# Gate and up biases of the experts in separate halves of TensorE's rows

### What does this kernel compute?

```python
def clamped_swiglu(gu):
    gate, lin = jnp.split(gu, 2, axis=-1)
    gate = jnp.minimum(gate, SWIGLU_LIMIT)
    lin = jnp.clip(lin, -SWIGLU_LIMIT, SWIGLU_LIMIT)
    return (lin + 1.0) * (gate * jax.nn.sigmoid(SWIGLU_ALPHA * gate))

def expert_block(args):
    xb, e = args                       # w_gu[e]: 1024 x 2048, b_gu[e]: 2048
    hid = clamped_swiglu(xb @ w_gu[e] + b_gu[e])
    return hid @ w_down[e] + b_down[e]
```

### What was edited?

`bgu` keeps the same 64 rows of biases, now as 128 rows of 1024: rows 0 to 31 upper and 32 to 63 lower parts of the gate half, rows 64 to 95 upper and 96 to 127 lower parts of the up half. Each of the four bias matmuls of a block takes 64 rows of `sel` and `bgu` in place of 128; gate and up alternate, so that the order of the banks is 0, 2, 1, 3. Loading, rounding and subtracting of the biases and the row numbers that `sel` is compared with follow the new layout.

```diff
--- before.py
+++ after.py
@@ -180,7 +180,7 @@
         wpart = [[view(parts, 2 * KD * TM + (2 * i + half) * 512, 512) for half in range(2)] for i in range(2)]
         assert 2 * KD * TM + 2048 <= STAGES * 2 * FF + 4 * KD * SLOTS
         vec_rows = view(ring, ROWS_AT + 3 * D, P, rows=32)
-        bgu_rows = view(misc, 0, 2 * FF, rows=2 * E)
+        bgu_rows = view(misc, 0, FF)
         slot_int = misc[:, 2 * FF:2 * FF + SLOTS].bitcast(I32)
 
         mixT = view(misc, 0, KD, T)
@@ -207,7 +207,7 @@
         ones_h = sb("ones_h", [P, P], BF16)
         vecT = sb("vecT", [P, 32])
         G_MIX, G_ATT, G_CONV, CONV_W, CONV_B = 0, 8, 12, 16, 28
-        bgu = sb("bgu", [P, 2 * FF], F32R)
+        bgu = sb("bgu", [P, FF], F32R)
         bgu_row = sb("bgu_row", [P, 1])
         bgu_past = view(misc, 2 * FF + SLOTS, 1)
         sel = sb("sel", [P, SLOTS], F32R)
@@ -396,8 +396,8 @@
                     sp_.wait_ge(w_used, last_unit(last_job({"cx": "k", "cc": "q", "cb": "cx"}[kind])) + 1)
                 sp_.dma_start(win[n], w_in[0, :, g * 512:(g + 1) * 512].rearrange("(k p) f -> p k f", p=P)).then_inc(win_in[n], 16)
                 if n == 1:
-                    for r in range(2):
-                        sp_.dma_start(bgu_rows[r * E:(r + 1) * E, :], b_gu[0]).then_inc(bgu_in, 16)
+                    for r in range(4):
+                        sp_.dma_start(bgu_rows[r * E:(r + 1) * E, :], b_gu[0, :, (r // 2) * FF:(r // 2 + 1) * FF]).then_inc(bgu_in, 16)
 
             sp_.wait_ge(w_used, len(w_units))
             sp_.dma_start(wo, w_out[0].rearrange("(k p) f -> p k f", p=P)).then_inc(wo_in, 16)
@@ -655,8 +655,10 @@
                 mm.then_inc(pair_used, step_of(it, g))
 
             def gate_and_up_biases():
-                for b in range(4):
-                    pe.matmul(banks[b][0:SLOTS, :], sel[:, :], bgu[:, b * 512:(b + 1) * 512], start=True, stop=False)
+                for b in range(2):
+                    for half in range(2):
+                        rows = slice(half * 2 * E, (half + 1) * 2 * E)
+                        pe.matmul(banks[2 * half + b][0:SLOTS, :], sel[rows, :], bgu[rows, b * 512:(b + 1) * 512], start=True, stop=False)
 
             def down_pair(it, j, low, skip=0):
                 g = GU_PAIRS + j
@@ -671,7 +673,7 @@
             pe.wait_ge(idx_copied, 1)
             pe.wait_ge(xs_in, 16)
             turn(xs, xs_turned)
-            pe.wait_ge(bgu_ready, 1)
+            pe.wait_ge(bgu_ready, 2)
             pe.wait_ge(xsT_hi, 1)
             pe.wait_ge(xsT_lo, 1)
             gate_and_up_biases()
@@ -767,8 +769,8 @@
             for t in range(2, len(HEAD_UNITS) + 2):
                 w_upper(t)
                 if t == len(HEAD_UNITS) // 2:
-                    act.wait_ge(bgu_in, 32)
-                    act.activation(bgu[0:2 * E, :], bgu_rows, ACT.Copy).then_inc(bgu_hi, 1)
+                    act.wait_ge(bgu_in, 64)
+                    act.activation(bgu[:, :], bgu_rows, ACT.Copy).then_inc(bgu_hi, 1)
                 for n in range(HEAD_JOBS):
                     if evac_by_act(n) and last_unit(n) == t - 2:
                         kind, c, h = jobs[n]
@@ -1033,10 +1035,11 @@
                     if not evac_by_act(n) and last_unit(n) == t - 2:
                         read_out(n)
 
-            v.memset(bgu[2 * E:P, :].bitcast(F32), 0.0)
             v.wait_ge(bgu_hi, 1)
-            v.tensor_tensor(bgu[E:2 * E, :], bgu_rows[E:2 * E, :], bgu[E:2 * E, :].bitcast(F32), ALU.subtract).then_inc(bgu_ready, 1)
-            v.wait_ge(bgu_ready, 1)
+            for r in (1, 3):
+                low_rows = slice(r * E, (r + 1) * E)
+                v.tensor_tensor(bgu[low_rows, :], bgu_rows[low_rows, :], bgu[low_rows, :].bitcast(F32), ALU.subtract).then_inc(bgu_ready, 1)
+            v.wait_ge(bgu_ready, 2)
             v.wait_ge(slots_ready, 1)
             v.wait_ge(rows_ready, 1)
 
@@ -1385,8 +1388,13 @@
             row_no = slot_int[:, 8:9]
             step(g.iota(row_no, pattern=[[0, 1]], base=0, channel_multiplier=1))
             step(g.tensor_copy(bgu_row[:, :], row_no))
-            step(g.tensor_scalar(bgu_past, bgu_row[:, :], float(E), -float(E), ALU.is_ge, ALU.mult))
-            g.tensor_tensor(bgu_row[:, :], bgu_row[:, :], bgu_past, ALU.add).then_inc(rows_ready, 1)
+            for turn_no in range(3):
+                step(g.tensor_scalar(bgu_past, bgu_row[:, :], float(E), -float(E), ALU.is_ge, ALU.mult))
+                ins = g.tensor_tensor(bgu_row[:, :], bgu_row[:, :], bgu_past, ALU.add)
+                if turn_no < 2:
+                    step(ins)
+                else:
+                    ins.then_inc(rows_ready, 1)
             step(g.memset(neg_tri, -1.0))
 
             g.affine_select(out=neg_tri, in_=neg_tri, compare_op=ALU.is_ge, fill=0.0, base=0, pattern=[[-1, P]], channel_multiplier=1).then_inc(masks_ready, 1)
```

### What does the profiler show before the change?

One profiled execution on the slowest core, in us unless ns is written; L12 is line 12 of the kernel. 1 busy time (PEld: TensorE's weight loads), 2 busy tenths in 40 slices (PEclk: granted clock), 3 DMA queues, 4 the chain that ended last, 5 costly groups with the idle time before them and its releaser, 6 DMA issues.

```text
span 1625.5 us, 20745 instructions
## 1 busy us (share of the span) xinstructions
PE 1528.3 (94%) x6895; PEld 1043.5 (64%) x6895; DVE 1250.4 (77%) x1161; ACT 999.7 (62%) x806; POOL 229.5 (14%) x232
## 2 busy tenths in 40 slices
PE   6999999897789999999999999999999999999992
PEld 5874555244557777777777777777777777777760
DVE  4242553122789999999999999999999999999977
ACT  4233333211377777777777777777777777777751
POOL 2001211100111112111111121111112111111110
PEclk9999999798789999999999999999999999999995
DMA  6200100253669999999999999999999999999927
GB/s 222 104 0 11 43 0 18 86 201 129 234 255 369 358 366 365 366 369 368 359 372 363 364 367 364 372 356 369 364 360 365 365 370 370 361 369 359 368 72 279
DMA packets 91080, 453.18 MB, mean 279 GB/s; under 512 B 11296, under 2 KB 11328, under 8 KB 57200
## 3 DMA queue, kind: packets, MB, share of 16 engines
q1 hardware_dynamic: 83552, 436.07, 71.3%
q0 software_dynamic: 7504, 16.79, 3.0%
HBM read 444.83 MB, written 17.56 MB: 284 GB/s over the span
## 4 chain that ended last, share of the span: by engine, by line
PE 77%; DVE 3%; issue 1%; ACT 1%; DMA 0%; POOL 0%; DVEq 0%; ACTq 0%; POOLq 0%
PE bank L646 66%; PE bank L609 3%; PE bank L640 3%; PE bank L659 2%; DVE res L1338 1%; DVE low L1260 1%; PE bank L730 1%; PE bank L525 1%; PE bank L598 0%; PE bank L577 0%; PE bank L634 0%; DMA misc<-ffn_rows,tok_idx 0%; DVE ring L1345 0%; PE bank L588 0%; ACT parts L865 0%
## 5 line engine op out<-in xcount | busy, mean ns | idle before, releaser
L646 PE MATMUL bank<-parts 128*96 128x512 f32 x3072 | 993.1, 398 | 8.2 <-DVE low L1260 5.9
L1260 DVE TENSOR_TENSOR low<-ring,parts 128x2048 fp32r<-128x2048 f32 x384 | 870.7, 2288 | 68.5 <-ACT parts L865 66.6
L865 ACT ACTIVATE parts<-ring 128x2048 fp32r<-128x2048 f32 x384 | 737.8, 1923 | 279.1 <-PE bank L646 279.1
L646 PEld LDWEIGHTS bank<-parts 128*96 128x96 f32 x3072 | 499.4, 163 | 219.1 <-DVE low L1260 9.0
L646 PE MATMUL bank<-low,parts 128*96 128x512 f32 x1536 | 608.5, 396 | 0.0
L646 PEld LDWEIGHTS bank<-low,parts 128*96 128x96 f32 x1536 | 250.2, 163 | 102.1
L1435 POOL DMA_INDIRECT misc<-ffn_rows,tok_idx x32 | 80.1, 2505 | 961.4 <-DVE tok_idx L1196 961.4
L514 PE MATMUL bank<-parts 128*128 128x512 f32 (+4 forms) x888 | 156.1, 336 | 2.3 <-DVE parts L967 1.7
L514 PEld LDWEIGHTS bank<-parts 128*128 128x128 f32 (+1 forms) x888 | 132.9, 196 | 24.8 <-issue 5.1
L802 ACT ACTIVATE ring<-ring 128x128 f32<-128x128 f32 (+4 forms) x40 | 20.1, 502 | 123.1 <-DVE ring L1059 123.1
L1059 DVE TENSOR_SCALAR ring<-bank 128x128 int32<-128x128 int32 (+4 forms) x40 | 21.0, 528 | 93.8 <-PE bank L541 93.8
(11 more groups left out here) (197 smaller groups left out, 838.8 us busy)
## 6 DMA issues: line engine op xcount, KB each, us to landing
ring<-in_w_gu_dram SPq DMA_DIRECT2D x256, 1024.0 KB, 5.9
ring<-in_w_down_dram SPq DMA_DIRECT2D x128, 1024.0 KB, 5.0
ring<-in_w_in_dram SPq DMA_DIRECT2D x6, 2048.0 KB, 9.3
ring<-choice_rows SPq DMA_DIRECT2D x8, 1024.0 KB, 11.9
ring<-in_w_out_dram SPq DMA_DIRECT2D x1, 4096.0 KB, 12.9
res<-in_x_dram SPq DMA_DIRECT2D x4, 512.0 KB, 5.1
ffn_rows<-ring SPq DMA_DIRECT2D x4, 512.0 KB, 2.8
out_dram<-ring SPq DMA_DIRECT2D x4, 512.0 KB, 2.7
```

Of the source, the lines that this page charges most:

```text
L646: mm = pe.matmul(out_bank[0:SLOTS, :], lhs[:, x_half, k, :], w[:, q * 512:(q + 1) * 512], start=(start and n == 0), stop=(stop and n == 2))
L865: act.activation(stage[:, g % STAGES, :, :], src, ACT.Copy).then_inc(hi_done, step_of(it, g))
L1260: v.tensor_tensor(dst, src, stage[:, g % STAGES, :, :].bitcast(F32), ALU.subtract).then_inc(lo_done, step_of(it, g))
```

### What were the times without the change?

| what | value |
|---|---|
| measured time, median of 3 runs | 1625.46 us (1620.08 to 1627.39) |
| time of the profiled execution | 1627.7 us |
| its span in the profile | 1625.5 us |
| PE busy | 1528.3 us, 94% of the span |
| DVE busy | 1250.4 us, 77% |
| ACT busy | 999.7 us, 62% |
| chain that ended last | PE 77%, L646 alone 66%, L659 2% |
| bytes moved | 453.18 MB, 279 GB/s on average |

### What was expected?

TensorE was taken to bound the experts' stage; pairing bias matmuls would save 0.46 us a block, 14.7 us over 32, less about 0.05 us a block, leaving 13 us. Predicted 1612 us, range 1607 to 1627.

### Did it help?

Change in run time: -0.56%.

| kernel | median | executions | lowest to highest |
|---|---|---|---|
| before | 1626.81 us | 13 | 1620.08 to 1631.44 |
| changed | 1618.30 us | 13 | 1612.75 to 1624.82 |

The ratio is 0.9944, with a 95% interval of 0.9925 to 0.9962: faster by 8.5 us.

The account below looks back on a forecast made before the run.

Parts of the forecast that it names:

- TensorE sets the pace in the experts' stage: Experts' stage: TensorE busy for all of 1000 us, so time spared it per block is spared in the span.
- lost to the loads: Experts' stage: 1.3% faster needs about 371 GB/s of loads, which could swallow a few microseconds; most should arrive.
- Gate and up matmuls on different rows run side by side: Each block's bias matmuls: two slots of 0.23 us instead of four, 14.7 us saved in all.
- the number that was forecast: Bias matmuls of a block: 0.46 us saved by running gate and up side by side.
- Weight loads per half and the way back to 128 rows cost some 0.05 us a block: Around each block's bias matmuls: an estimated cost of 0.05 us, leaving 13 us of the 14.7 us.
- The bias preparation lies off the chain: Ahead of the experts: smaller rounding, no zeros to write, four short GpSimd operations more, all off the chain.
- The strongest way to the other side: Bias matmuls: halves don't overlap and changing between 64 and 128 rows drains the array, 0.1 us a block, 1629 us.
- 1612 us, range 1607 to 1627: Whole kernel: predicted time and range, with chance 0.64 of being faster by over 0.5%.
- 13 us: Experts' stage, all 32 blocks: gain left of 14.7 us after the estimated 0.05 us a block of switching cost.

### Why the prediction came out right in total, and where its steps missed

The main cause of the measured gain (1626.8 to 1618.3 us, ratio 0.9944, and 0.9955 when timed again) is two things of about the same size. The bias matmuls give about 2.5 to 3.3 us: 0.08 us in each of 32 blocks, which is 2.5, and 1617.9 (two executions) against 1621.2 us (eight) when they alone were changed and executions at the same mean clock of 0.967 are compared. (Over all its executions that kernel came to 0.9989 of before, 0.9968 to 1.0009, which by itself does not tell a small gain from none.) The rest comes from the preparation of the biases, which no longer has a memset of 1.76 us on VectorE just ahead of the attention: with that memset alone moved to the start of the kernel the time fell to 0.9974 of before (0.9956 to 0.9992), and TensorE's mean granted clock was 0.963 or lower in 1 of 12 executions instead of 13 of 23 timed beside it (30 of 55 over two sessions). The new preparation with the bias matmuls on all 128 rows came to 0.998 (0.9959 to 1.000).

- **TensorE sets the pace in the experts' stage: right.** It is busy for all of 1000 us in both traces, and the queue of the weight loads waits for it for 755 us before and 754 after. The block's period moved with the bias group, 35.84 to 35.77 us. The DMA share stayed at 0.97; nothing was lost to the loads.
- **Gate and up matmuls on different rows run side by side: right.** The two of a pair start in the same 0.01 us. From the last product ahead of the four bias matmuls to the second product behind them, the kernel with all four on rows 0 to 63 took 1.74 us, the changed kernel with its pairs 1.28: the pairs give 0.46 us a block, the number that was forecast. The Trainium skill, "TensorE: Matmul & The Clock Gate", section "The mechanism", says that tiles on different row groups overlap and start about 4 ns apart; the trace agrees as far as its 0.01 us can tell.
- **Weight loads per half and the way back to 128 rows cost some 0.05 us a block: wrong, and this is the term that was mis-sized.** It is 0.36 us. With the four matmuls on rows 0 to 63, so that nothing could overlap, that stretch went from 1.38 to 1.74 us and the kernel to 1637.7 us, 1.0075 of before. At each change between 128 and 64 rows the weights are no longer loaded one slot ahead but start with their matmul, and the weight-load side of TensorE (PEld) is idle for 0.39 us ahead of them; that matmul and the next one each come about 0.09 us late, four slots in all. So 0.46 - 0.36 = 0.10 us was left in the stretch and 0.08 in the period of a block, which is 2.5 to 3.2 us in all and not 13. The same section of the Trainium skill says that a weight load overlaps with matmuls in flight only where the row group differs. The trace of before does not agree: there, loads for all 128 rows start at 1210.57 us and every 0.23 us after it, each while a matmul on the same rows runs. It fits what the section says ahead of that, that a load is also pulled ahead when it goes to the background weight buffer. At the first matmul behind each change between 128 and 64 rows, the traces show no load ahead.
- **The bias preparation lies off the chain: wrong.** The memset alone, moved away from that place, made the kernel faster by 0.26% (0.08 to 0.44). As plain time the preparation looks nearly off the chain: with the new preparation alone the median at a clock of 0.967 was 1621.0 us (five executions) against 1621.2 (eight). But VectorE's time there bears on TensorE and its clock. With eight memsets more at that place TensorE waited 9.41 us for the first masks of the attention, its granted clock was 0.50 behind the wait, and the kernel took 18.7 us more than the changed one, though VectorE had been held for only 9.3.
- **The strongest way to the other side, no overlap and 0.1 us a block for the change of rows, 1629 us.** It named the right cost with a third of its size. The overlap did come, which kept the result on the fast side.
- **1612 us, range 1607 to 1627.** The 1618 us lies inside, but the steady part by itself would have given about 1624, still inside and far from 13 us. That the total is nearer than the steps is luck: a gain that was not forecast, from the preparation, filled a part of the gap.

What stays open is the link between the memset and the clock. One reading, argued and not shown: where the clock is high at 101 us, the 24 projection matmuls ahead of the masks take 3.1 us instead of 5.5, TensorE then reaches the masks before VectorE has them, pauses, and the granted clock falls behind the pause. Such a pause was seen only with eight memsets, and the reading doesn't account for the trace of the kernel before. That execution was itself one at a low mean clock (0.959), yet its 24 matmuls ran at a granted clock of 0.50 and TensorE did not wait for the masks. Its clock was low at 290 to 320 us, 0.57 to 0.73 against 0.83 to 1.00 in the changed kernel, though both kernels had started the same step of the attention at 290.0 to 290.1 us. So the memset changes how often the mean clock is low, and by which path it does so is not known. The Trainium skill, page "TensorE: Matmul & The Clock Gate", section "What's actually happening", says that the clock of TensorE follows how busy it has been, with 1.2 and 2.4 GHz as its two levels. The traces agree on the levels: the 24 matmuls took 5.51 us at a granted clock of 0.50 in the kernel before, and 3.12 us at 1.00 in the kernel with eight memsets more, where in both TensorE had waited 2.7 us for VectorE just ahead. How much of the median is the share of low clocks and how much a small plain gain of the preparation is not settled either: between the medians of before and after lie 5.8 to 8.5 us, and the two parts, timed alone (the bias matmuls, then the preparation), give 0.9989 x 0.998 = 0.9969, or 5 us.

### What carries over to other kernels?

Two matmuls of 64 rows on different halves of the array do run in the slot of one, but entering and leaving that mode from a stream of 128-row matmuls has a price per visit (0.36 us here against a gain of 0.23 us per pair): with two pairs it nearly eats the gain, and one pair would lose, as an estimate from the same numbers. Work that prepares something small on another engine belongs where that engine waits anyway, not ahead of a stage that TensorE is about to wait for. Where the executions of one kernel differ by 0.7%, put each one's granted clock beside its time before the difference is read as work.

### What did the runs show of the hardware that was not expected?

- A change between 128 and 64 rows, in either direction, stops the loading of weights one slot ahead: slots of 0.33 and 0.31 us instead of 0.23, for 0.36 us there and back.
- Between two 64-row matmuls of the same half the slot is again 0.23 us from the second on: the four on one half span 1211.51 to 1212.61 us with starts at 1211.51, 1211.82, 1212.06 and 1212.29.
- The spread of one kernel's time follows the mean granted clock: in the kernel before, executions at 0.961 took 1625.6 to 1632.2 us, those at 0.967 took 1620.7 to 1622.7. In all the profiled executions the clock was 1.00 from 500 to 1500 us, so the loss does not lie there; in the kernel before it was 0.57 to 0.73 at 290 to 320 us.
- A memset of 1.76 us on VectorE, moved by 100 us, changed the share of executions at a mean clock of 0.963 or lower from 13 of 23 to 1 of 12 in one session (30 of 55 in the kernel before over two).
